# Cached index keys scored in two halves of the array's rows, in place of a matrix of two blocks and zeros

## The chip, the cores and the metric

The kernel runs on one core of a Trainium2 chip. The metric is the device time of one execution in microseconds (us). The engines are TensorE (PE; its weight loads have rows of their own, PEld), VectorE (DVE), ScalarE (ACT), GpSimd (POOL) and SyncE (SP), which here only issues transfers.

## The reference, cut to what matters

The program is one step of a two-layer decoder for a prompt group (1024 tokens) and a sample group (8 sequences of 4 new tokens, each with 8192 cached tokens). In layer 0 every sample query picks 256 cached tokens by an index score, and attends over those alone. The change touches only this score for the cached tokens:

```
def index_scores(qi, wi, ki):
    s = einsum('bthd,bsd->bths', qi, ki) * (IDX_DIM ** -0.5)
    return einsum('bths,bth->bts', relu(s), wi * (IDX_HEADS ** -0.5))

past_ki = cache_kidx[layer, page_table].reshape(Bd, past, IDX_DIM)
```

There are 8 heads (h) of 64 elements (d), 4 queries (t) for each of 8 sequences (b), and one key of 64 elements for a cached token (s). For one sequence every key of 64 elements meets 4 x 8 = 32 query vectors. The kernel leaves out the positive scale factors, which do not alter which scores are largest.

## The kernel before, in words

The program is a row of stages with a barrier between them. The stage at hand is `score_sample`, between the projection of the index queries and keys (`project_rows`, "iq" and "ik") and the stage that picks the 256 best (`select_sample`, together with the projection of "aq", "ak", "av", "bi", "bg"). In the trace it takes the time from some 135 to some 242 us.

The cached keys of one sequence come in 4 jobs, so there are N = 32 jobs. For a job POOL gathers 128 rows of 16 tokens each (1024 elements) by an indirect transfer into one of four buffers of `keys` (L1461). A row of 1024 elements is 8 pairs of tokens. PE turns each pair, 128 x 128, into `ps` banks 0 and 1 or 4 and 5 (`turn`, L1482: 8 transposes), ACT copies them into `keysT` (L1517, two copies), and there a column of 128 rows holds the key of one token of the pair in rows 0 to 63 and the key of the other in rows 64 to 127.

`multiply` (L1490) then makes 8 matmuls, one for each pair. `keysT` is the operand that is loaded into the array (128 rows by 128 columns), and the matrix `iq_blocks` (`bd`) passes through it: 128 rows by 64 columns, with the 32 query vectors in rows 0 to 63 of the first 32 columns and again in rows 64 to 127 of the last 32, and zeros in the rest. So one matmul gives the products of both tokens with all 32 query vectors. All 8 fill one bank of `ps` (2 or 3) with 512 columns.

DVE takes such a bank, keeps what is above zero and multiplies by the head weights into `part` (L1546, 128 x 512), and sums over the heads into `key_scores` (L1550). `multiply(j)` waits for `weighted` of job j - 2, whose bank it fills anew, and for the copies of its own job. PE's order is written out in the loop: `turn(0)`, `turn(1)`, `multiply(0)`, `turn(2)`, `multiply(1)`, and so on to `turn(31)`, `multiply(30)`, `multiply(31)`.

Ahead of the loop PE turns the index queries (L1469, bank 7), DVE copies them into `iq_blocks` (L1532, after it has filled it with zeros in L1523), and PE scores the new tokens' own keys (L1472, bank 6), which DVE weights and sums (L1539, L1541, `new_summed`). After the loop the new tokens' scores are turned (L1500), `key_scores` is turned (L1506) and copied into `found` (L1562).

In the trace each fp32 matmul has two records of PE, and two of PEld: the array is loaded and passed through twice for it. "128*64" in a row stands for 128 rows by 64 columns of the array, the "128x64" behind it for what passes through. A transpose has one record of each.

Elsewhere in the kernel there are matmuls on half of the array's rows, which the rows below show: L1834 (`attend_sample`, heads in turn from rows 0 to 63 and 64 to 127, into two banks) and L921 (`mix_prompt`, the same, with 128 columns loaded).

Of the kernel before, what the change touches and what calls it, by code (L numbers as in the profile page):

```python
# [9 lines left out]
ALU, ACT, AX = mybir.AluOpType, mybir.ActivationFunctionType, mybir.AxisListType  # L10


P = 128
D = 1024
SEQ = 1024
BD, TD = 8, 4
NS = BD * TD
# [3 lines left out]
H, DH = 8, 64  # L21
# [1388 lines left out]
def score_sample(k, ctx, block):  # L1410

    io, ps = k.io, k.ps
    N = BD * 4
    E16 = PAGE // 8
# [3 lines left out]
    keysT = k.sb(ctx, "keysT", [P, 2, 8, P])  # L1418
    part = k.sb(ctx, "part", [P, 2, 8 * 2 * TD * H])
    iq2 = k.sb(ctx, "iq_twice", [NS, H, 2, DH])  # L1420
    bd = k.sb(ctx, "iq_blocks", [P, BD, 2, TD, H])
    wb = k.sb(ctx, "iw_all", [P, NS, H])
    sc = k.sb(ctx, "key_scores", [P, E16, 4, NS])
    newp = k.sb(ctx, "new_part", [NS, NS * H])
    news = k.sb(ctx, "new_scores", [NS, NS])
    newt = k.sb(ctx, "new_turned", [NS, NS])
    newb = k.sb(ctx, "new_bias", [NS, NS])
# [37 lines left out]
    @block.tensor  # L1465
    def _(pe):
        pe.wait_ge(small_landed, 64)
        for h in range(H):
            m = pe.transpose(ps[:, 7, h * NS:(h + 1) * NS], iq2[:, h].rearrange("p a d -> p (a d)"), k.ident[0:NS, 0:NS])  # L1469
        m.then_inc(iq_turned, 1)  # L1470
        pe.wait_ge(blocks_made, 1)
        pe.matmul(ps[0:NS, 6, 0:NS * H].rearrange("p (b q) -> p b q", b=BD), k.ikT[0:DH, SEQ:R],  # L1472
                  bd[0:DH, :, 0].rearrange("p b t h -> p b (t h)"), start=True, stop=True).then_inc(new_scored, 1)

        def turn(j):
            pe.wait_ge(g_landed[j % 4], 16 * (j // 4 + 1))
            for a in range(2):
                if j >= 2:
                    pe.wait_ge(copied, 2 * j + a - 3)
                for e in range(4):  # L1480
                    x = 2 * (4 * a + e) * DH
                    m = pe.transpose(ps[:, 4 * (j % 2) + a, e * P:(e + 1) * P], keys[:, j % 4, x:x + 2 * DH], k.ident[:])  # L1482
                m.then_inc(turned, 1)

        def multiply(j):
            if j >= 2:
                pe.wait_ge(weighted, j - 1)
            pe.wait_ge(copied, 2 * j + 2)
            for e in range(8):
                m = pe.matmul(ps[:, 2 + j % 2, e * 64:(e + 1) * 64], keysT[:, j % 2, e, :],  # L1490
                              bd[:, j // 4].rearrange("p a t h -> p (a t h)"), start=True, stop=True)
            m.then_inc(multiplied, 1)

        for j in range(N + 1):
            if j < N:
                turn(j)
            if j:
                multiply(j - 1)
        pe.wait_ge(new_summed, 1)
        pe.transpose(ps[0:NS, 7, 0:NS], news[:], k.ident[0:NS, 0:NS]).then_inc(new_turned, 1)  # L1500

        pe.wait_ge(reduced, 1)
        for e in range(E16):
            if e % 4 == 0 and e >= 8:
                pe.wait_ge(sc_copied, e // 4 - 1)
            m = pe.transpose(ps[:, 4 + (e // 4) % 2, (e % 4) * P:(e % 4 + 1) * P], sc[:, e].rearrange("p a q -> p (a q)"), k.ident[:])  # L1506
            if e % 4 == 3:
                m.then_inc(sc_turned, 1)
# [10 lines left out]
    @block.vector  # L1519
    def _(dve):  # L1520
        dve.wait_ge(pt_landed, 128)
        dve.tensor_scalar(index[:], pages[:], 8.0, k.part[:, 0:1], ALU.mult, ALU.add).then_inc(indexed, 1)
        dve.memset(bd[:], 0.0)  # L1523
        dve.memset(k.found[:, QUARTER:QUARTER + TD], UNSEEN)
        dve.drain()
        dve.memset(newp[0:1, 0:1], 0.0).then_inc(zeroed, 1)
        dve.wait_ge(iq_turned, 1)
        for a in range(2):
            rows = slice(a * DH, (a + 1) * DH)
            src = ps[rows, 7, 0:H * NS].rearrange("p (h b t) -> p h b t", h=H, b=BD)  # L1530
            for t in range(TD):
                dve.tensor_copy(bd[rows, :, a, t, :], src[:, :, :, t].rearrange("p h b -> p b h"))  # L1532
        dve.drain()
        dve.memset(newp[0:1, 0:1], 0.0).then_inc(blocks_made, 1)

        dve.wait_ge(new_scored, 1)
        dve.wait_ge(small_landed, 64)
        dve.drain()
        dve.scalar_tensor_tensor(newp[:], ps[0:NS, 6, 0:NS * H], 0.0, wb[0:NS].rearrange("p q h -> p (q h)"), ALU.max, ALU.mult)  # L1539
        dve.drain()  # L1540
        dve.tensor_reduce(news[:], newp[:].rearrange("p (q h) -> p q h", h=H), AX.X, ALU.add).then_inc(new_summed, 1)  # L1541
        for j in range(N):
            b, a = j // 4, j % 4
            dve.wait_ge(multiplied, j + 1)
            w = wb[:, b * TD:(b + 1) * TD, :].rearrange("p t h -> p (t h)")
            dve.scalar_tensor_tensor(part[:, j % 2].rearrange("p (e n) -> p e n", n=TD * H),  # L1546
                                     ps[:, 2 + j % 2, :].rearrange("p (e n) -> p e n", n=TD * H), 0.0,
                                     w[:, None, :].broadcast_to([P, E16, TD * H]), ALU.max, ALU.mult).then_inc(weighted, 1)
            dve.drain()
            dve.tensor_reduce(sc[:, :, a, b * TD:(b + 1) * TD], part[:, j % 2].rearrange("p (e t h) -> p e t h", e=E16, h=H),  # L1550
                              AX.X, ALU.add)
        dve.drain()
        dve.memset(newp[0:1, 0:1], 0.0).then_inc(reduced, 1)
        dve.wait_ge(new_turned, 1)
        dve.tensor_tensor(newt[:], ps[0:NS, 7, 0:NS], newb[:], ALU.add)
        dve.drain()
        dve.tensor_reduce(newq[:], newt[:].rearrange("p (b s) -> p s b", b=BD), AX.X, ALU.max).then_inc(new_ready, 1)
        for g in range(4):

            dve.wait_ge(sc_turned, g + 1)  # L1560
            dst = k.found[:, 0:QUARTER].rearrange("p (n e) -> p e n", e=E16)
            dve.tensor_copy(dst[:, 4 * g:4 * g + 4, :], ps[:, 4 + g % 2, :].rearrange("p (e n) -> p e n", n=P)).then_inc(sc_copied, 1)  # L1562
# [1272 lines left out]
```

## Time and profile before

| | |
|---|---|
| median of 3 runs | 3355.28 us (3355.25 to 3357.48) |
| the profiled execution | 3357.43 us, of which its span is 3355.3 us |
| mean granted clock of TensorE | 0.952 of full speed |
| PE busy | 3026.7 us (90%) |
| DVE, ACT, POOL busy | 1705.9, 801.9, 492.2 us |

All durations are from the one profiled execution. PE's busy share over the whole span says little about this stage, where the stretches of the span have to be read apart. Starts and durations of PE overlap: a matmul's record of some 270 ns runs on while the next begin, so the pace is read from starts, or from the length of a group of records divided by its count. PEclk is the share of full clock that was granted (1.00 is 2.4 GHz, 0.50 is 1.2 GHz).

### The profile page before, as it was taken

What the parts mean: (1) busy time and instruction counts of PE and PEld (TensorE: products, weight loads), DVE (VectorE), ACT (ScalarE), POOL (GpSimd) and SP (SyncE); (2) the same over time, 40 slices, a digit from 0 to 9 for tenths busy, and PEclk for the clock granted to TensorE, in tenths of its full rate; (3) what the DMA queues carried; (4) which work ended last, traced back from release to release, by engine and by line L of the source; (5) the groups of instructions that cost most, each with busy time, mean ns of one, the idle gap of its engine ahead of it and who ended that gap; (6) DMA issues with size and microseconds to landing.
All of it is one profiled execution on the core that took longest, in us unless ns stands there. A gap on an engine that the chain in (4) does not pass through costs nothing. (4 is left out here: it accounts for less than half of the span.)

```text
span 3355.3 us, 42147 instructions
## 1 busy us (share of the span) xinstructions
PE 3026.7 (90%) x17344; PEld 2592.3 (77%) x17344; DVE 1705.9 (51%) x2105; ACT 801.9 (24%) x1215; POOL 492.2 (15%) x498
## 2 busy tenths in 40 slices
PE   6889999998778878899999999995499999999998
PEld 3584444576256657899999999894399999999988
DVE  2159983799257654433334333646734333333454
ACT  2231135333135632311111111321211111111232
POOL 1424334434643213000000000000000000000000
PEclk8899999999889988999999999997699999999999
DMA  2251210442631123111111111111011111111011
GB/s 88 67 151 45 86 58 28 124 130 79 196 111 32 33 58 114 56 45 51 38 51 38 51 51 38 40 32 51 26 43 39 51 51 38 51 38 51 26 51 66
DMA packets 160172, 207.63 MB, mean 62 GB/s; under 512 B 17062, under 2 KB 121038, under 8 KB 159965
## 3 DMA queue, kind: packets, MB, share of 16 engines
q1 hardware_dynamic: 144869, 154.24, 14.4%
q0 software_dynamic: 15104, 50.47, 5.1%
q8 instruction: 156, 2.56, 0.3%
q14 instruction: 43, 0.35, 0.0%
HBM read 182.13 MB, written 22.78 MB: 61 GB/s over the span
## 5 line engine op out<-in xcount | busy, mean ns | idle before, releaser
L1982 PE MATMUL ps<-h_split,w_split 128*128 128x352 f32 x7488 | 1218.3, 324 | 17.6 <-DVE w_split L2452 8.2
L1982 PEld LDWEIGHTS ps<-h_split,w_split 128*128 128x128 f32 x7488 | 1208.9, 189 | 24.5 <-issue 12.2
L1982 PE MATMUL ps<-hidden,w_split 128*128 128x352 f32 x3456 | 566.2, 323 | 0.0
L1982 PEld LDWEIGHTS ps<-hidden,w_split 128*128 128x128 f32 x3456 | 558.0, 188 | 0.0
L428 PE MATMUL ps<-w_chunk,hT 128*128 128x512 f32 (+3 forms) x1008 | 401.4, 552 | 27.0 <-DMA w_chunk<-in_w_in 27.0
L428 PEld LDWEIGHTS ps<-w_chunk,hT 128*128 128x128 f32 (+1 forms) x1008 | 169.7, 183 | 231.9 <-issue 199.8
L2490 DVE TENSOR_TENSOR xT<-xT,ps 128x1056 f32<-128x1056 f32 x176 | 220.5, 1253 | 203.1 <-PE ps L1982 202.8
L2469 DVE TENSOR_TENSOR hT<-hT,ps 128x1056 f32<-128x1056 f32 x44 | 55.0, 1254 | 362.5 <-PE ps L1982 362.5
L2343 ACT CAST w_split<-hT 128x2048 fp32r<-128x2048 f32 (+1 forms) x82 | 145.4, 1773 | 388.3 <-PE ps L1982 388.3
L2452 DVE TENSOR_TENSOR w_split<-hT,w_split 128x2048 fp32r<-128x2048 f32 (+1 forms) x82 | 175.0, 2134 | 80.5 <-ACT w_split L2343 79.3
L737 DVE TENSOR_SCALAR_CACHE_REDUCE score_hits<-xT,threshold 128x384 uint8<-128x384 f32 (+2 forms) x198 | 174.2, 942 | 3.2
L2479 DVE TENSOR_TENSOR hT<-hT,ps 128x1056 f32<-128x1056 f32 x44 | 55.2, 1254 | 235.2 <-PE ps L1982 235.2
L2364 ACT ACTIVATE hT<-hT 128x1056 f32<-128x1056 f32 x44 | 47.9, 1088 | 443.0 <-DVE hT L2469 442.8
L2369 ACT CAST hidden<-hT 128x1056 fp32r<-128x1056 f32 x44 | 47.3, 1076 | 422.9 <-DVE hT L2479 422.9
L599 PE MATMUL ps<-hT,w_gate_tile 128*128 128x352 f32 x384 | 124.3, 460 | 1.2 <-DMA w_gate_tile<-in_w_in 1.2
L457 ACT ACTIVATE raw<-ps 128x512 f32<-128x512 f32 (+3 forms) x63 | 34.2, 543 | 316.8 <-PE ps L428 316.8
L497 POOL TENSOR_TENSOR rope_part<-raw,rope 128x512 f32<-128x512 f32 (+3 forms) x72 | 72.7, 1029 | 186.5 <-ACT raw L457 185.3
L1982 PE MATMUL ps<-mix_split,w_out_split 128*128 128x352 f32 x576 | 99.0, 330 | 0.0
L1982 PEld LDWEIGHTS ps<-mix_split,w_out_split 128*128 128x128 f32 x576 | 94.2, 193 | 0.1
L599 PEld LDWEIGHTS ps<-hT,w_gate_tile 128*128 128x128 f32 x384 | 68.1, 191 | 28.5 <-issue 1.5
L1131 DVE COPY_PREDICATED g_att<-g_level,ps 128x512 f32<-128x512 int32 (+1 forms) x67 | 47.9, 714 | 78.2 <-PE ps L975 75.0
L702 POOL TENSOR_TENSOR xT<-xT 128x384 f32<-128x384 f32 (+5 forms) x42 | 70.9, 1688 | 96.7 <-ACT xT L692 93.9
(337 smaller groups left out, 3213.8 us busy)
## 6 DMA issues: line engine op xcount, KB each, us to landing
hT<-in_w_up SPq DMA_DIRECT2D x44, 1024.0 KB, 5.3
hT<-in_w_down SPq DMA_DIRECT2D x22, 1024.0 KB, 4.9
w_chunk<-in_w_in SPq DMA_DIRECT2D x6, 2048.0 KB, 8.5
hT<-in_w_ple_gate SPq DMA_DIRECT2D x16, 512.0 KB, 3.8
x_rows<-in_x_prompt SPq DMA_DIRECT2D x8, 512.0 KB, 4.6
w_gate_tile<-in_w_in SPq DMA_DIRECT2D x8, 512.0 KB, 4.2
w_out_raw<-in_w_out SPq DMA_DIRECT2D x8, 512.0 KB, 4.3
x_rows<-in_x_prompt SPq DMA_DIRECT2D x16, 256.0 KB, 3.0
```

Of the source, the lines that this page charges most:

```text
L428: m = pe.matmul(ps[0:n, j % 4, 0:width[c]], hT[:, d, r * P:r * P + n], w[:, i % 2, d, 0:width[c]], start=d == 0, stop=d == KD - 1)
L497: pool.tensor_tensor(part[0:n, a, 0:cols].rearrange("p (h t d) -> p h t d", h=heads, t=2), v, table[:, a, :, :][:, None, :, :].broadcast_t ...
L599: m = pe.matmul(ps[:, b + g, 0:GC], w[:, i % 2, d, :], hT[:, d, g * GC:(g + 1) * GC], start=d == 0, stop=d == KD - 1)
L702: pool.tensor_tensor(sc, sc, self.relu[:, u % 2, 0:(i + 1) * P], ALU.add).then_inc(self.summed, 1)
L737: dve.tensor_scalar(self.hit(i), mask_of(self.k, i), self.cand[:, n:n + 1].bitcast(F32), None, op, ALU.add, accum_out=self.count[:, n:n + 1])
L1131: dve.copy_predicated(att[0:n, :, 0:n], level[0:n, lvl, 0:n][:, None, :].broadcast_to([n, BH, n]), src).then_inc(placed, 1)
L1982: m = pe.matmul(out, w[a], x[b][:, g * GC:(g + 1) * GC], start=first and i == 0, stop=last and i == 2)
L2343: act.copy(ws[:, slot, 0, 0:cols], raw_flat(k, slot, cols)).then_inc(w_high, 1)
L2452: dve.tensor_tensor(ws[:, slot, 1, 0:cols], raw_flat(k, slot, cols), ws[:, slot, 0, 0:cols].bitcast(F32), ALU.subtract).then_inc(w_ready, 1)
L2469: dve.tensor_tensor(grouped(gate[:, i, :]), grouped(rstd), bank_cols(ps, 3 * i), ALU.mult).then_inc(gate_taken, 1)
L2479: dve.tensor_tensor(grouped(exact), grouped(gate[:, i, :]), bank_cols(ps, 3 * i), ALU.mult).then_inc(drained, 1)
L2490: dve.tensor_tensor(x, x, bank_cols(ps, 3 * (d % 2)), ALU.add).then_inc(drained, 1)
```

## The change

The matrix with zeros is gone. `iq_turned` (`iqt`) holds the 32 query vectors of a sequence once in rows 0 to 63 and once in rows 64 to 127, with 32 columns for a sequence. For each pair of tokens `multiply` makes two matmuls in place of one: one with rows 0 to 63 of `keysT` and `iq_turned`, one with rows 64 to 127, each 64 rows by 128 columns loaded and 32 columns passed through. The first of a pair goes to bank 2 or 3, the second to bank 6 or 7, each with 256 columns. DVE's L1546 becomes two instructions of 128 x 256 that write the two halves of `part`, interleaved as before, so L1550 stays as it is. As banks 6 and 7 are used in the first two jobs, `multiply(0)` and `multiply(1)` wait for `new_summed`; the transpose of the new scores goes to bank 0. The fill with zeros (L1523) is gone.

```diff
-    bd = k.sb(ctx, "iq_blocks", [P, BD, 2, TD, H])
+    iqt = k.sb(ctx, "iq_turned", [P, BD, TD, H])
...
         pe.matmul(ps[0:NS, 6, 0:NS * H].rearrange("p (b q) -> p b q", b=BD), k.ikT[0:DH, SEQ:R],
-                  bd[0:DH, :, 0].rearrange("p b t h -> p b (t h)"), start=True, stop=True).then_inc(new_scored, 1)
+                  iqt[0:DH].rearrange("p b t h -> p b (t h)"), start=True, stop=True).then_inc(new_scored, 1)
...
         def multiply(j):
             if j >= 2:
                 pe.wait_ge(weighted, j - 1)
+            else:
+                pe.wait_ge(new_summed, 1)
             pe.wait_ge(copied, 2 * j + 2)
             for e in range(8):
-                m = pe.matmul(ps[:, 2 + j % 2, e * 64:(e + 1) * 64], keysT[:, j % 2, e, :],
-                              bd[:, j // 4].rearrange("p a t h -> p (a t h)"), start=True, stop=True)
+                for a in range(2):
+                    rows = slice(a * DH, (a + 1) * DH)
+                    m = pe.matmul(ps[:, 2 + 4 * a + j % 2, e * TD * H:(e + 1) * TD * H], keysT[rows, j % 2, e, :],
+                                  iqt[rows, j // 4].rearrange("p t h -> p (t h)"), start=True, stop=True)
             m.then_inc(multiplied, 1)
...
         pe.wait_ge(new_summed, 1)
-        pe.transpose(ps[0:NS, 7, 0:NS], news[:], k.ident[0:NS, 0:NS]).then_inc(new_turned, 1)
+        pe.transpose(ps[0:NS, 0, 0:NS], news[:], k.ident[0:NS, 0:NS]).then_inc(new_turned, 1)
...
-        dve.memset(bd[:], 0.0)
...
             for t in range(TD):
-                dve.tensor_copy(bd[rows, :, a, t, :], src[:, :, :, t].rearrange("p h b -> p b h"))
+                dve.tensor_copy(iqt[rows, :, t, :], src[:, :, :, t].rearrange("p h b -> p b h"))
...
-            dve.scalar_tensor_tensor(part[:, j % 2].rearrange("p (e n) -> p e n", n=TD * H),
-                                     ps[:, 2 + j % 2, :].rearrange("p (e n) -> p e n", n=TD * H), 0.0,
-                                     w[:, None, :].broadcast_to([P, E16, TD * H]), ALU.max, ALU.mult).then_inc(weighted, 1)
+            both = part[:, j % 2].rearrange("p (e s n) -> p e s n", s=2, n=TD * H)
+            for s in range(2):
+                x = dve.scalar_tensor_tensor(both[:, :, s, :], ps[:, 2 + 4 * s + j % 2, 0:8 * TD * H].rearrange("p (e n) -> p e n", e=8), 0.0,
+                                             w[:, None, :].broadcast_to([P, 8, TD * H]), ALU.max, ALU.mult)
+            x.then_inc(weighted, 1)
             dve.drain()
```

The order of the work is otherwise as before on every engine.

## Rows read from the trace of the kernel before

**Rows 1.** Busy time by stretch; count of instructions in brackets.

```profile
core 0: us, PE busy (x) PEld busy (x) DVE busy (x) ACT busy (x) POOL busy (x), PEclk, DMA share, GB/s
190.00:200.00 10.00, 10.00 (x94) 10.00 (x93) 5.39 (x8) 4.30 (x8) 3.75 (x4) 1.00 0.67 206
250.00:260.00 10.00, 3.28 (x4) 1.51 (x5) 9.71 (x7) 0.00 (x0) 0.00 (x0) 0.51 1.02 373
```

**Rows 2.** Groups by line and shape, 130 to 245 us: busy us, mean ns, idle before.

```profile
L1490 PE MATMUL ps<-iq_blocks,keysT 128*128 128x64 f32 x512 | 60.6, 272 | 0.0
...
L1517 ACT COPY keysT<-ps 128x512 f32<-128x512 f32 x64 | 34.6, 588 | 64.1 <-PE ps L1482 64.1
...
L1546 DVE SCALAR_TENSOR_TENSOR part<-ps,iw_all 128x512 f32<-128x512 f32 x32 | 22.1, 692 | 39.0 <-PE ps L1490 39.0
L1550 DVE TENSOR_REDUCE key_scores<-part 128x64 f32<-128x512 f32 x32 | 22.0, 686 | 2.9
...
L1539 DVE SCALAR_TENSOR_TENSOR new_part<-ps,iw_all 32x256 f32<-32x256 f32 x1 | 0.4, 412 | 1.2 <-PE ps L1472 1.2
```

**Rows 3.** Timeline, weight loads of one job: start us, length us of the group.

```profile
190.45 1.86 PEld L1490 LDWEIGHTS ps<-iq_blocks,keysT 128*128 128x128 f32 x16
...
192.18 0.92 PEld L1482 LDWEIGHTS ps<-ident,keys 128*128 128x128 f32 x8
...
193.06 1.86 PEld L1490 LDWEIGHTS ps<-iq_blocks,keysT 128*128 128x128 f32 x16
```

**Rows 4.** Timeline, half-row matmuls of L921, two narrow stretches and one wider.

```profile
957.31 0.27 PE L933 MATMUL ps<-ident,xT 128*128 128x128 f32 x1
...
957.51 0.49 PE L921 MATMUL ps<-kT,qT 64*128 64x128 f32 x4
...
957.51 0.19 PEld L921 LDWEIGHTS ps<-kT,qT 64*128 64x128 f32 x2 [0.17 <-issue]
...
957.62 0.19 PEld L921 LDWEIGHTS ps<-kT,qT 64*128 64x128 f32 x2
```

**Rows 5.** Groups by line and shape: L1834 and, with 32 columns loaded, L975.

```profile
L975 PE MATMUL ps<-g_uq,g_uk 128*32 128x32 f32 x16 | 0.9, 199 | 0.0
...
L1834 PE MATMUL ps<-qT,kT 64*32 64x32 f32 x16 | 0.6, 238 | 1.1 <-PEq L124 1.1
```

**Rows 6.** Timeline of L1834, then of L975's last short matmuls.

```profile
618.53 0.64 PE L1834 MATMUL ps<-qT,kT 64*32 64x32 f32 x16 [1.07 <-PEq L124]
...
1215.87 0.44 PE L975 MATMUL ps<-g_uq,g_uk 128*32 128x32 f32 x8
...
1216.24 0.74 PEld L1021 LDWEIGHTS ps<-g_val,g_ker 128*128 128x128 f32 x6
```

**Rows 7.** Busy time and clock: the loop's start, L1834's stretch, L1030's two.

```profile
150.44:153.90 3.46, 3.46 (x17) 3.46 (x17) 0.82 (x2) 1.76 (x3) 0.94 (x1) 0.50 0.83 298
...
618.40:619.20 0.80, 0.64 (x16) 0.50 0.00 0
...
1239.70:1242.80 3.10, 3.10 (x8) 1.00 0.00 0
1242.90:1246.20 3.30, 2.93 (x5) 0.50 0.56 159
```

**Rows 8.** Timeline, what PE and DVE do around 1240 and ahead of the loop.

```profile
1239.72 4.09 PE L1030 MATMUL ps<-probT,g_ker 32*128 32x512 f32 x8
...
144.34 0.48 DVE L1523 MEMSET iq_blocks<- 128x512 f32 x1
...
151.11 0.41 DVE L1541 TENSOR_REDUCE new_scores<-new_part 32x32 f32<-32x256 f32 x1
...
153.69 2.03 PEld L1490 LDWEIGHTS ps<-iq_blocks,keysT 128*128 128x128 f32 x16
```

**Rows 9.** Timeline, the loop's end and the next stage's first matmuls.

```profile
236.09 0.69 DVE L1546 SCALAR_TENSOR_TENSOR part<-ps,iw_all 128x512 f32<-128x512 f32 x1 [0.32 <-PE ps L1490]
...
237.77 0.86 PEld L1506 LDWEIGHTS ps<-ident,key_scores 128*128 128x128 f32 x8 [1.70 <-DVE new_part L1553]
...
256.72 18.54 PE L428 MATMUL ps<-w_chunk,hT 128*128 128x512 f32 x39 [15.21 <-DMA w_chunk<-in_w_in]
```

More of the change, by code:

```diff
@@ L1554, in _ @@
         dve.wait_ge(new_turned, 1)
-        dve.tensor_tensor(newt[:], ps[0:NS, 7, 0:NS], newb[:], ALU.add)
+        dve.tensor_tensor(newt[:], ps[0:NS, 0, 0:NS], newb[:], ALU.add)
         dve.drain()
```

## The prediction

> **What bounds the kernel now.** I read the busy time by stretch first. In the middle of the loop PE and its weight loads are busy in all 10.00 us of ten, at full clock, while DVE is busy in 5.39, ACT in 4.30 and POOL in 3.75 [rows 1]. The groups by line say the same from the other side: no idle time stands before L1490 on PE, while DVE's L1546 waited 39.0 us in 32 times for it, and ACT waited 64.1 us for the transposes [rows 2]. So this stage lasts as long as PE's instructions in it, and whatever PE gains or loses moves the end of the stage. Behind the stage is a barrier, then a projection that waits for its weights, while PE runs little and the clock is at half in most of the time [rows 1, 9]. All of that moves along with the end of the stage and hides nothing.
>
> What is PE bound by inside? The timeline of the weight loads gives the pace: the 16 loads of a `multiply` go from 190.45 to 192.18, which is 1.73 us or 0.108 each, the 8 of a `turn` from 192.18 to 193.06, 0.88 us or 0.110 each, and the job's period is 2.61 us [rows 3]. A pass of `multiply` has 64 columns passing through and one of `turn` has 128, yet the pace is the same. So `multiply` does not wait for the columns that pass through. It waits for the load of 128 columns. The zeros of `iq_blocks`, which the change takes away, cost nothing here.
>
> **The change part by part.**
>
> *The loads of the two halves.* Before, `multiply` has 16 loads of 128 rows by 128 columns. Now it has 32 of 64 rows by 128 columns, 16 on each half of the rows. Their cost depends on two things. Is a load of half the rows shorter? And do the halves run side by side? L921 answers both. Its first two half-row loads begin together at 957.51 (two records of 0.18 to 0.19 us within a length of 0.19), the next two together at 957.62 [rows 4]. So the halves run at the same time, and one load of 64 rows by 128 columns still takes 0.11 us. L1834 shows the same for a longer row of alternate heads: 16 passes in 0.64 us with a mean of 0.238, so 0.40 us for 15 steps, or 0.027 each [rows 5, 6]. The clock there was at half [rows 7], and even so issue would be no limit to 32 passes in 1.73 us, 0.054 each. I take 16 x 0.108 = 1.73 us for `multiply`, as before. The bounds are 32 x 0.027 = 0.86 us, if a half-row load were as short as L1834's with its 32 columns, and 32 x 0.108 = 3.46 us, if the halves did not overlap. I am at the row with the same 128 columns.
>
> *The switch between whole and half rows.* This is the new cost. `turn` uses the whole array, `multiply` now halves. In steady work the next weight load is done while the last matmul passes through, so starts are 0.11 apart. In [rows 4] the last whole-row matmul starts at 957.31, and the first half-row load only at 957.51: 0.20 us later, and its matmul comes after that load. In steady work that load would have begun with the matmul at 957.31 or just behind it. Worked through for a job: `turn` has its first load at 0, matmuls from 0.107 at 0.109 each, the last at 0.87, and the load of `multiply` at 0.87 + 0.20 = 1.07. Before it was 0.88. That is 0.19 us for the way in. For the way out the matmul is short: 32 columns. The nearest row is L975 with 32 columns loaded: 8 passes of 0.44 us with a mean of 0.199, so the last starts at 1216.11, and the next load on the whole array at 1216.24, 0.13 later [rows 5, 6]. `multiply` then has its last matmul at 0.107 + 15 x 0.108 = 1.73 us, and the next load at 1.86 against 1.73 before. That is 0.13 us. Sum: 0.32 us for a job, a period of 2.93 us. The loop goes 31 times into the halves and 30 times out to a `turn` (the last two `multiply` stand together, and behind them L1500 was on a smaller part of the array already). 31 x 0.19 + 30 x 0.13 = 9.8 us. Bounds: nothing, if the switch is taken in the shadow of loads pulled ahead, and 61 x 0.20 = 12.2 us plus 31 x 0.11 = 3.4, if every switch costs a full wait and one more exposed load: 0 to 15.6 us. A gain is excluded here, since before there is no switch at all.
>
> The Trainium skill says of it, in "TensorEngine Tiling (Array Packing)", section "Key Properties", that a change of tiling mode (not of the tile alone) drains TensorE. It names no price. By that rule alone each of the 61 switches costs something; the 0.20 us in [rows 4] agrees with it.
>
> *DVE.* One instruction of 128 x 512 at 0.692 becomes two of 256 columns. The nearest row is L1539, 256 columns in 0.412 us [rows 2]. So 2 x 0.412 + some 0.08 between them = 0.90, 0.21 more. With L1550's 0.686 and the gaps (0.1 each) DVE has some 1.8 us of work in a period of 2.93. It stays ahead; PE waits for `weighted` of a job two back. The cover is 1.1 us. Only behind the last `multiply` does nothing cover it: the row of the end goes from 236.09 (L1546) over L1550 to L1506 at 237.77 [rows 9], and there it is 0.2 us more. Without the cover it would be 32 x 0.2 = 6.7 us.
>
> *Before the loop.* The fill with zeros (0.48 us at 144.34) stood while PE waited for its transfers until after it, and hid behind them; gone it gives nothing. The eight copies stay, into other strides: 0, between -0.1 and 0.1. The new wait for `new_summed` comes true at 151.52 (151.11 + 0.41), while the first `multiply` starts at 153.69 [rows 8]: nothing. Behind that wait on PE is the whole loop, so it would cost whatever it exceeds 2.2 us. The bank for the last small transpose has long been read. ACT's two copies (2 x 0.588 of 2.93) and POOL's gathers (0.94 each by 3.75 for 4 in [rows 1]) have more room than before.
>
> *Sum.* 9.8 + 0.2 = 10.0 us. Against the profiled execution, 3357.43 us with a span of 3355.3, that is 3367.4 us. That execution lay 2.15 us above the median of the runs, 3355.28; my forecast for a median is 3355.28 + 10.0 = 3365.3 us. I put its own range at 3362 to 3369, which takes the switch from 0.20 to 0.43 us a job and 1 us for later stretches in which the clock comes up earlier or later.
>
> **The rivals.**
>
> *The clock falls in the loop.* PE at L1030 shows what may happen: 3.10 us of 3.10 busy at full clock with matmuls on 32 of the 128 rows, and then the granted clock is 0.50 while it still works [rows 7, 8]. The new `multiply` uses half the rows at a time, and only 32 columns pass. Against it: each job still has 8 full transposes, and the halves run together. Also for it: the loop starts at half clock (17 matmuls in 3.46 us, 0.204 each), and must come up [rows 7]; the 16 transposes at the start, before any half-row matmul, are the same as before, and behind them it had come up. At half clock a job is 24 x 0.204 = 4.9 us and 0.6 for the switches, 5.5 against 2.61, so 31 x 2.9 = 90 us: some 3445 us. Chance 9%.
>
> *The halves do not overlap in a long row.* L921 shows only two passes on each half behind each other. If a queue order kept the two halves apart, `multiply` would be 3.46 us: 32 x 1.73 = 55 us on top of 10, 3420 us. L1834 with 16 passes at 0.027 speaks against it. Chance 6%. A smaller form is a pace of a load plus a short pass, 0.108 + 0.027 = 0.135: 16 x 0.027 x 32 = 14 us more, 3379 us. Chance 6%.
>
> *Faster: the load was not the bound with half rows.* If a load of half rows took half the time in a long row, `multiply` would be 0.87 us, which saves 0.87 a job from the point on at which the loads of both halves together take less than 1.41 us (that is 1.73 less the 0.32 of the switches). Net 0.55 x 31 = 17 us less: 3338 us. The 0.11 us between the loads of L921 [rows 4] speaks against it. Chance 4%. The Trainium skill, "TensorEngine Tiling (Array Packing)", section "Theoretical Speedup", gives up to twice the speed where the contracted dimension is at most 64; that rule would make this rival the forecast. No row here bears it out for a kernel that had already filled the other rows with a second token.
>
> *No change to be measured: switches mostly hidden.* If loads on the halves are pulled ahead of the last transposes, only the way out costs, 30 x 0.13 = 4 us: 3359 us. [Rows 4] show the load 0.20 us late with PE otherwise free to take it, against this. Chance 9%.
>
> **How the numbers follow.** The forecast has 66%, the rivals 9, 6, 6, 4 and 9 in 100. A change under 0.2%, 6.7 us, I count as none; that is about what a measurement of this kernel can tell. The forecast is 10.0 us over, and in some 2 of its 66 parts it would come out under 6.7. So slower 66 - 2 + 21 = 85%, the same 11%, faster 4%. For the range I leave out the faster case, the clock and the full serial case (19%) and take in the rest: 3359 to 3380 us.
>
> **What would show it.** In the profile after: the load of L1494 in a `multiply` spans 1.7 to 1.8 us for 32 loads; the period of a job is 2.93 us; between the last transpose and the first half-row load stand 0.20 us; the idle time of PEld in the loop is put down to issue, some 10 us in all or a bit less; PE still has hardly an idle time in its own rows, since a matmul's record covers 0.27 us; DVE's L1551 or thereabouts takes 0.41 us. The stretch of the loop at 1.00 clock says that the clock held. I am wrong if the period is 2.6 (switches hidden), 2.1 (loads shorter), 3.4 (pace of load plus pass) or 4.7 us and over (no overlap, or half clock).

## The result and the profile after

| | before | after |
|---|---|---|
| median of 7 runs | 3355.85 us (3355.25 to 3362.57) | 3369.99 us (3364.70 to 3447.20) |
| ratio, 95% interval | | 1.0029 (1.0018 to 1.0039) |
| profiled execution, its span | 3357.43, 3355.3 us | 3364.70, 3362.9 us |
| mean granted clock of that execution | 0.952 | 0.951 |

The change makes the kernel slower by 0.29%, some 10 us. That ratio leaves out two of the seven runs after, which took 3447.20 and 3444.76 us with a mean granted clock of 0.927 and 0.928; cold_halves below bears on why. The median of the other five is 3367.39 us.

The timeline of PE's weight loads in the kernel after, over one job (start, length of the group), answers to [rows 3]:

```profile
190.76 1.86 PEld L1494 LDWEIGHTS ps<-iq_turned,keysT 64*128 64x128 f32 x32 [0.17 <-DVE part L1551]
192.66 0.86 PEld L1482 LDWEIGHTS ps<-ident,keys 128*128 128x128 f32 x8
193.69 1.86 PEld L1494 LDWEIGHTS ps<-iq_turned,keysT 64*128 64x128 f32 x32 [0.17 <-DVE part L1551]
```

The job's period is 193.69 - 190.76 = 2.93 us; before it was 2.61. A `multiply` takes 1.90 us to the next `turn` (1.73 before), and a `turn` 1.03 us to the next `multiply` (0.88 before). There are 32 loads in 1.86 us now, in the same stretch as 16 before, so they go in pairs. The idle 0.17 us ahead of each `multiply` is put down to DVE's L1551, but DVE had long finished with the bank, and the same 0.17 stands under "issue" in the first jobs. I read it as the switch of the array from whole to half rows. The last matmuls before each of the two switches of a job, one by one from the same trace:

```profile
192.45 0.28 PE L1494 MATMUL ps<-iq_turned,keysT 64*128 64x32 f32 x2
...
193.49 0.27 PE L1482 MATMUL ps<-ident,keys 128*128 128x128 f32 x1
```

The last matmuls on half rows start at 192.45, and the next load on whole rows at 192.66. The last whole-row transpose starts at 193.49, and the next load on half rows at 193.69. So the load comes some 0.20 us behind the start of the last matmul both ways; in the kernel before, the load and that matmul start together (both at 192.18 and at 193.06).

The groups by line and shape, 130 to 252 us, answer to [rows 2]:

```profile
L1494 PE MATMUL ps<-iq_turned,keysT 64*128 64x32 f32 x1024 | 63.0, 274 | 0.0
L1494 PEld LDWEIGHTS ps<-iq_turned,keysT 64*128 64x128 f32 x1024 | 59.6, 188 | 5.2 <-DVE part L1551 4.8 <-issue 0.3
...
L1551 DVE SCALAR_TENSOR_TENSOR part<-ps,iw_all 128x256 f32<-128x256 f32 x64 | 24.2, 419 | 46.5 <-PE ps L1494 46.5
L1555 DVE TENSOR_REDUCE key_scores<-part 128x64 f32<-128x512 f32 x32 | 21.9, 686 | 2.9
```

Loads of 64 rows have a record of 0.188 us where those of 128 rows had 0.192. DVE waits for PE longer than before (46.5 against 39.0 us), so its longer row costs nothing inside the loop.

The busy time by stretch answers to [rows 1] and [rows 7], the timeline at the end to [rows 9]:

```profile
149.30:152.40 3.10, 3.10 (x15) 0.50 0.82 312
152.70:162.70 10.00, 10.00 (x143) 1.00 0.68 210
190.00:200.00 10.00, 10.00 (x136) 1.00 0.61 189
```

```profile
244.36 0.76 DVE L1551 SCALAR_TENSOR_TENSOR part<-ps,iw_all 128x256 f32<-128x256 f32 x2 [0.25 <-PE ps L1494]
...
246.10 1.57 PEld L1510 LDWEIGHTS ps<-ident,key_scores 128*128 128x128 f32 x8 [1.77 <-DVE new_part L1558]
...
265.26 3.58 PE L428 MATMUL ps<-w_chunk,hT 128*128 128x512 f32 x4 [14.95 <-DMA w_chunk<-in_w_in]
```

I take as the loop's length the time from the first `turn` to the turning of `key_scores`: 150.44 to 237.77 before, 87.3 us, and 149.22 to 246.10 after, 96.9 us. So the loop is 9.6 us longer. The spans differ by 7.6 us, since in the execution after the stage began 1.3 us earlier, and what comes behind 265.26 was 0.9 us shorter. The loop's length is the better measure of the change in one execution, and the table below gives it for every kernel.

| kernel | loop, us | clock at full in the loop | time, us (runs) |
|---|---|---|---|
| before | 87.3 | from 154.0 to its end | 3355.85 (7) |
| after | 96.9 | from 152.5 | 3369.99 (7) |
| one_half | 172.9 | 153.2 to 156.6 | 3448.19 (1) |
| halves_apart | 254.8 | 153.5 to 156.9 | 3530.13 (1) |
| dve_split | 87.2 | from 153.2 | 3352.43 (1) |
| two_jobs | 134.1 | in pieces | 3410.93 (5) |
| cold_halves | 179.8 | never | 3451.95 (4) |
| cold_whole | 93.8 | from 164.5 | 3373.76 (4) |
| warm_halves | 95.4 | all of it | 3370.64 (5) |
| warm_whole | 85.8 | all of it | 3358.90 (11) |
| all_halves_warm | 132.9 | to 160.1 | 3406.80 (4) |
| small_loaded | 86.4 | from 153.9 | 3357.50 (11) |
| halves_wide_warm | 76.4 | all of it | 3345.94 (6) |
| cold_halves_wide | 181.4 | never | 3455.93 (4) |

The times were not all taken on the same chip. Beside them the kernel before had a median of 3359.62 us (one_half to two_jobs, 9 runs), 3358.73 (cold_halves to warm_whole, 15), 3359.33 (all_halves_warm and small_loaded, 15) and 3358.07 (the two wide ones, 10). The loops and clocks are those of one profiled execution each.

### The profile page after: what moved, and what is told of

It reads as the page before. It is cut to its first block and busy times, and to the rows that moved or that the text cites. A ratio compares the mean times of both kernels' runs of the same rounds, so it can differ in the third digit from the quotient of the medians.

```text
span 3362.9 us, 43204 instructions
## 1 busy us (share of the span) xinstructions
PE 3038.5 (90%) x17856; PEld 2596.7 (77%) x17856; DVE 1706.7 (51%) x2136; ACT 801.9 (24%) x1215; POOL 492.6 (15%) x498
## 3 DMA queue, kind: packets, MB, share of 16 engines
q8 instruction: 160, 2.62, 0.3%
## 5 line engine op out<-in xcount | busy, mean ns | idle before, releaser
L428 PE MATMUL ps<-w_chunk,hT 128*128 128x512 f32 (+3 forms) x1008 | 401.2, 552 | 26.4 <-DMA w_chunk<-in_w_in 26.4
L428 PEld LDWEIGHTS ps<-w_chunk,hT 128*128 128x128 f32 (+1 forms) x1008 | 169.6, 183 | 231.3 <-issue 199.7
```

Source lines behind the costliest of these rows:

```text
L428: m = pe.matmul(ps[0:n, j % 4, 0:width[c]], hT[:, d, r * P:r * P + n], w[:, i % 2, d, 0:width[c]], start=d == 0, stop=d == KD - 1)
```

## The experiments

**one_half.** The loop over the halves, `for a in range(2)` in `multiply`, becomes `range(1)`, and DVE reads the first half's bank twice.

> Leaves out the matmuls on rows 64 to 127, so one of two tokens is not scored (DVE reads the first half's bank twice in its place). Theory (the two halves run beside each other, and the load of 128 columns is the pace): nothing is gained by leaving one half out. 16 loads of multiply span 1.8 us, the job's period stays 2.93 us at full clock, and the loop some 97 us. Rival (the halves share something and one half alone would be quicker): a period clearly under 2.93, down to 2.1 us. If the clock is at half in the loop, the period is some 5.6 us under both, and the loads' pace 0.21 in place of 0.11 us.

The timeline of the weight loads of one_half, first at full clock and then at half clock, and below it that of cold_halves, which has both halves and was at half clock as well:

```profile
153.28 1.86 PEld L1494 LDWEIGHTS ps<-iq_turned,keysT 64*128 64x128 f32 x16 [0.27 <-issue]
155.18 0.86 PEld L1482 LDWEIGHTS ps<-ident,keys 128*128 128x128 f32 x8
...
194.03 3.48 PEld L1494 LDWEIGHTS ps<-iq_turned,keysT 64*128 64x128 f32 x16 [0.33 <-issue]
197.58 1.57 PEld L1482 LDWEIGHTS ps<-ident,keys 128*128 128x128 f32 x8
199.48 3.48 PEld L1494 LDWEIGHTS ps<-iq_turned,keysT 64*128 64x128 f32 x16 [0.33 <-issue]
```

```profile
195.14 3.49 PEld L1494 LDWEIGHTS ps<-iq_turned,keysT 64*128 64x128 f32 x32 [0.33 <-issue]
198.69 1.57 PEld L1482 LDWEIGHTS ps<-ident,keys 128*128 128x128 f32 x8
200.59 3.49 PEld L1494 LDWEIGHTS ps<-iq_turned,keysT 64*128 64x128 f32 x32 [0.33 <-issue]
```

16 loads on one half take 3.48 us, 32 on both take 3.49, and both periods are 5.45 us. The second half costs nothing. With one half left out the granted clock was at 1.00 only from 153.2 to 156.6, so at full clock there is one job alone: there 16 loads on one half take 1.90 us (153.28 to 155.18), as the 32 on both did in the changed kernel.

**halves_apart.** The two loops of `multiply` change places.

```diff
-            for e in range(8):
-                for a in range(2):
+            for a in range(2):
+                for e in range(8):
...
```

> All 8 matmuls on rows 0 to 63 first, then all 8 on rows 64 to 127, in place of pairs. Theory (the halves overlap because instructions of both stand next to each other in PE's order, and starts of matmuls keep near to that order): multiply becomes 32 loads of 0.108, 3.5 us, the job's period 4.7 us at full clock, some 54 us more than the changed kernel. Rival (PE takes loads from far ahead in its queue and order does not matter): the period stays 2.93 us and the time within 3 us of the changed kernel's.

At full clock, the timeline of halves_apart:

```profile
153.67 3.23 PEld L1494 LDWEIGHTS ps<-iq_turned,keysT 64*128 64x128 f32 x32 [0.24 <-issue]
156.94 1.14 PEld L1482 LDWEIGHTS ps<-ident,keys 128*128 128x128 f32 x6
```

`multiply` takes 3.27 us against 1.90, so the overlap rests on halves that take turns in the order. The theory was nearly right: the sum of 3.46 was not reached, as the second half begins some passes before the first is done. Then, at 156.9, the clock fell for the rest of the loop, and the whole came 170 us above the kernel before.

**dve_split.** Only DVE's part, from one bank.

```diff
...
+            pair = ps[:, 2 + j % 2, :].rearrange("p (e s n) -> p e s n", s=2, n=TD * H)
+            for s in range(2):
+                x = dve.scalar_tensor_tensor(both[:, :, s, :], pair[:, :, s, :], 0.0,
...
```

> The kernel before with only DVE's part of the change: its instruction of 128 x 512 becomes two of 128 x 256 from the same bank. Theory (DVE has cover): the two take 0.76 us a job together in place of 0.69, the period stays 2.61 us, the end of the loop moves by under 0.2 us, the whole by under 0.3. Rival (DVE's longer row is part of the cost): a period over 2.61 us, up to 6 us in all.

```profile
191.88 0.76 DVE L1549 SCALAR_TENSOR_TENSOR part<-ps,iw_all 128x256 f32<-128x256 f32 x2 [1.08 <-PE ps L1490]
192.73 0.69 DVE L1553 TENSOR_REDUCE key_scores<-part 128x64 f32<-128x512 f32 x1
194.50 0.76 DVE L1549 SCALAR_TENSOR_TENSOR part<-ps,iw_all 128x256 f32<-128x256 f32 x2 [1.08 <-PE ps L1490]
```

The period is 2.62 us and the loop 87.2 us, with 1.08 us of idle time on DVE a job. DVE's part costs nothing. (Its one run, 3352.43 us, is 4.1 us below the lowest of the nine of the kernel before beside it. The loop is not shorter, and a single run can't say more.)

**two_jobs.** Two `turn` and then two `multiply` together, four buffers of `keysT`.

```diff
-        for j in range(N + 1):
+        for j in range(0, N + 2, 2):
             if j < N:
                 turn(j)
+                turn(j + 1)
             if j:
+                multiply(j - 2)
                 multiply(j - 1)
...
```

> The changed kernel with two turns and then two multiplies together, and four buffers of keysT: half as many switches between whole and half rows. Theory (each way in costs 0.19 and each way out 0.13 us): two jobs take 2 x 2.61 + 0.32 = 5.54 us in place of 5.86, and the loop is 16 x 0.32 = 5 us shorter than in the changed kernel, some 3361 us as against 3366. Rival (the cost is not in the switch but in the half-row passes): two jobs still take 5.86 us, and nothing is gained.

The timeline of two_jobs while it was at full clock, and its clock in three stretches:

```profile
156.74 3.65 PEld L1494 LDWEIGHTS ps<-iq_turned,keysT 64*128 64x128 f32 x64 [0.17 <-issue]
160.43 1.73 PEld L1482 LDWEIGHTS ps<-ident,keys 128*128 128x128 f32 x16
162.33 4.00 PEld L1494 LDWEIGHTS ps<-iq_turned,keysT 64*128 64x128 f32 x64 [0.17 <-issue]
```

```profile
160.50:165.30 4.80, 4.80 (x71) 1.00 0.70 229
166.00:169.00 3.00, 3.00 (x19) 0.50 0.35 131
190.00:200.00 10.00, 10.00 (x82) 0.52 0.30 87
```

The first two jobs take 162.33 - 156.74 = 5.59 us against 5.86 for two of the changed kernel: one pair of switches less gives 0.27 us back, near the 0.32 expected. The gain is lost many times over: the clock fell at 165.6, rose again at 169.0, and went on rising and falling to the end of the loop. The order of the same passes is all that was changed. The ratio to before is 1.0157 (1.0143 to 1.0171). My expectation of 3361 us had left the clock out.

**cold_halves and cold_whole.** One more `multiply` between `turn(0)` and `turn(1)`, in each kernel's own form; here that of cold_halves.

```diff
+        turn(0)
+        pe.wait_ge(new_summed, 1)
+        for e in range(8):
+            for a in range(2):
+                rows = slice(a * DH, (a + 1) * DH)
+                pe.matmul(ps[:, 2 + 4 * a, e * TD * H:(e + 1) * TD * H], k.ident[rows, :],
+                          iqt[rows, 0].rearrange("p t h -> p (t h)"), start=True, stop=True)
...
```

> The changed kernel with one extra multiply (of the identity matrix, result overwritten) between turn(0) and turn(1), while the clock is still at half. So the loop's start is no longer 16 whole-row transposes in a row. The two times near 3446 of the changed kernel are explained by a theory: if the clock has not come up at the loop's start, the mix of whole-row transposes and half-row passes of 32 columns never brings it up, and the whole loop goes at half pace, 31 x 2.7 = 84 us more. Then all runs of this kernel lie at 3445 to 3455 us, with PEclk 0.50 all through the loop. Rival (those two times come from elsewhere, such as transfers or another part of the kernel): this one lies at 3366 to 3372 plus 4 us for the added multiply, the clock up in the loop.

> The kernel before with the same addition: one extra multiply in its own form (128 rows, 64 columns) between turn(0) and turn(1), at half clock. Theory: the old mix brings the clock up soon even if it did not come up at the start, so the whole is 3355 + 4 for the added multiply + up to 10 us for a later rise: 3359 to 3370 us. Rival (any start without 16 transposes in a row leaves the clock at half): 3435 us and over, as the old loop at half pace would take 84 us more too.

The stretches of PE, first of cold_halves, then of cold_whole:

```profile
150.00:160.00 10.00, 10.00 (x78) 0.50 0.51 159
190.00:200.00 10.00, 10.00 (x78) 0.50 0.37 105
```

```profile
150.00:160.00 10.00, 9.95 (x45) 0.50 0.57 187
160.00:170.00 10.00, 10.00 (x74) 0.78 0.48 146
190.00:200.00 10.00, 10.00 (x94) 1.00 0.71 208
```

PE is busy in ten of ten microseconds in both, and yet the clock stays at 0.50 through the whole loop in the one and comes up at 164.5 in the other. The four runs of cold_halves lie together (3451.20 to 3456.43 us, mean granted clock 0.925 to 0.928). So the same mix of `turn` and `multiply` ran at 1.00 for 92 us in the kernel after, where the clock had come up ahead of it, and at 0.50 for 180 us here, where it had not. The old mix came up by itself.

This is the likely account of the two runs at 3447.20 and 3444.76 us. The added `multiply` takes 3.6 us at half clock, so cold_halves without it is at some 3448 us, and the mean granted clocks agree (0.927 and 0.928). None of the 56 runs of the kernel before is above 3364.44 us, so what happened in them came with the change. But no trace of those two runs is kept, so it is argued and not shown, and one thing stays open: whether the clock never came up in them, or came up and fell again, as in one_half, which had it at 1.00 for 3.4 us only and took 3448.19 us. (cold_whole is 15 us above before; its loop accounts for 6.5 of them, the rest lies behind the loop and is left open.)

**warm_halves and warm_whole.** Transposes of the identity matrix where PE waits ahead of the loop.

```diff
+        def fill(n):
+            for i in range(n):
+                pe.transpose(ps[:, 0, (i % 4) * P:(i % 4 + 1) * P], k.ident[:], k.ident[:])
+
+        fill(96)
         pe.wait_ge(small_landed, 64)
...
         m.then_inc(iq_turned, 1)
+        fill(12)
```

> The changed kernel with some 112 whole-row transposes of the identity matrix (into a bank that is not in use) put where PE waits ahead of the loop, so that the clock is up when the loop starts. Theory: no run near 3446 us, all at 3361 to 3368 us, some 1.7 us less than the changed kernel's usual time as the first 16 transposes go at 0.11 in place of 0.22 us. The clock stays up in the loop, period 2.93 us. Rival (the clock falls within the loop, however it starts): runs near 3446 us still come, or the profile shows PEclk 0.50 in the loop.

> The kernel before with the same transposes put ahead of its loop. Theory: 1.5 to 2 us less than before, 3353 to 3355 us, as the loop's first 16 transposes go at full pace; the period stays 2.61 us. Rival (the transposes delay the gathers or the new tokens' scores): the same time as before or more.

The loops became 1.5 us shorter each (95.4 and 85.8 us), as expected. But 96 transposes were too many and put off the start of the loop, from some 13.7 us behind the page table's transfer to 15.9 us, and so nothing was gained: 1.0002 (0.9993 to 1.0011) for warm_whole, 1.0039 (1.0025 to 1.0053) for warm_halves. None of five runs of warm_halves (3366.65 to 3376.67) was near 3446 us. That fits the theory, but five runs against two in seven prove little by themselves. The clock was at 1.00 through the profiled loop, which says no more than that this one execution held it. The two loops also show that the change costs 9.6 us with the clock up from the start.

**all_halves_warm.** The transposes in halves of rows too, so that no switch is left in the loop.

```diff
-                    m = pe.transpose(ps[:, 4 * (j % 2) + a, e * P:(e + 1) * P], keys[:, j % 4, x:x + 2 * DH], k.ident[:])
+                    for r in range(2):
+                        rows = slice(r * DH, (r + 1) * DH)
+                        m = pe.transpose(ps[:, 4 * a + r, (e % 4) * DH:(e % 4 + 1) * DH], keys[rows, j % 4, x:x + 2 * DH], k.ident[rows, rows])
...
```

> The changed kernel, warmed as warm_halves is, with the transposes of turn in two halves of rows as well (each 64 rows by 128 columns loaded, 64 columns through it), so that nothing in the loop switches between whole and half rows. Theory (the 0.32 us a job are the two switches and nothing else): no gap between the loads of turn and multiply, 24 load steps of 0.108 or a period of 2.61 us at full clock and 24 x 0.213 = 5.1 us at half clock (against 5.45 in cold_halves). Few whole-row instructions are left, so I expect the clock to fall and the whole to come out near 3355 + 80 = 3435 us. Rival (half-row passes cost more by themselves): a gap stays between turn and multiply, with 2.93 and 5.45 us. Rival on the clock (it is up at the start and stays): some 3357 us.

The timeline of all_halves_warm while at full clock and then at half clock, and two of its stretches:

```profile
155.13 0.66 PEld L1491 LDWEIGHTS ps<-ident,keys 64*128 64x128 f32 x16
155.70 1.87 PEld L1503 LDWEIGHTS ps<-iq_turned,keysT 64*128 64x128 f32 x32
157.41 0.66 PEld L1491 LDWEIGHTS ps<-ident,keys 64*128 64x128 f32 x16
157.99 1.87 PEld L1503 LDWEIGHTS ps<-iq_turned,keysT 64*128 64x128 f32 x32
...
203.05 3.54 PEld L1503 LDWEIGHTS ps<-iq_turned,keysT 64*128 64x128 f32 x32
206.32 1.12 PEld L1491 LDWEIGHTS ps<-ident,keys 64*128 64x128 f32 x16
207.32 3.54 PEld L1503 LDWEIGHTS ps<-iq_turned,keysT 64*128 64x128 f32 x32
```

```profile
155.00:160.00 5.00, 5.00 (x110) 1.00 0.82 279
190.00:200.00 10.00, 10.00 (x120) 0.50 0.37 109
```

There is no idle time in these rows, and `multiply` takes 1.71 us (155.70 to 157.41): without the switch the half-row passes cost what the whole-row passes did. What I had not expected: `turn` takes 0.57 us in place of 0.88, so the period is 2.28 us, less than the 2.61 of the kernel before. At half clock it is 4.27 us (203.05 to 207.32), where I had expected 5.1, for the same reason: `multiply` takes 3.27 us, and `turn` 1.00. But the clock fell at 160.1 though it had been up at the start, and the whole was 1.4% slower than before.

**small_loaded.** The operands of `multiply` changed over.

```diff
-            for e in range(8):
-                m = pe.matmul(ps[:, 2 + j % 2, e * 64:(e + 1) * 64], keysT[:, j % 2, e, :],
-                              bd[:, j // 4].rearrange("p a t h -> p (a t h)"), start=True, stop=True)
+            for u in range(2):
+                m = pe.matmul(ps[:, 2 + j % 2, :], bd[:, j // 4, u].rearrange("p v a t h -> p (v a t h)"),
+                              keysT[:, j % 2, 4 * u:4 * u + 4, :].rearrange("p e n -> p (e n)"), start=u == 0, stop=u == 1)
...
```

> The kernel before with the operands of multiply changed over: two matmuls that load 128 columns of query vectors (one of two blocks and zeros for each four pairs) and pass the 512 columns of four turned pairs through, in place of eight that load 128 columns of keys. DVE's two instructions keep their shape, but what they sum is then in another order, so the picked tokens are others: it measures the pace alone, and leaves out the sum over heads that such a layout would need. Theory (the loop is bound by 24 loads of 128 columns a job): 4 passes of 512 columns at some 0.215 us, 0.86 in place of 1.73 us; the period goes to 1.75 us and the whole to some 3355 - 27 = 3329 us. Rival (DVE's 1.5 us or the gathers, which ran at 200 GB/s before and would need 300, take over): the period stops at 1.9 to 2.6 us with idle time on PE behind keys, and 0 to 22 us are gained.

```profile
195.83 0.30 PEld L1490 LDWEIGHTS ps<-keysT,iq_blocks 128*128 128x128 f32 x2
...
196.37 0.19 PEld L1490 LDWEIGHTS ps<-keysT,iq_blocks 128*128 128x128 f32 x1 [0.24 <-issue]
...
196.80 0.19 PEld L1490 LDWEIGHTS ps<-keysT,iq_blocks 128*128 128x128 f32 x1 [0.24 <-issue]
```

The period is 2.59 us (195.83 to 198.42) and nothing is gained, 0.9996 (0.9987 to 1.0005). My expectation had the wrong price: a pass of 512 fp32 columns takes 0.43 us (196.37 to 196.80), not 0.215. That is 0.84 ns for a column, the same as for a column of the loaded operand (0.108 us for 128). So it does not matter which of the two is long, and 4 x 0.43 = 1.72 us is the old 1.73. Neither of my two accounts is confirmed by it. The price could have been read in the kernel before, where fp32 columns pass 512 at a time at full clock:

```profile
279.40 7.03 PE L428 MATMUL ps<-w_chunk,hT 128*128 128x512 f32 x16
```

With a mean record of some 0.60 us the 15 steps take 6.43 us, 0.43 each.

**halves_wide_warm and cold_halves_wide.** 64 columns through each half, the same 32 twice.

```diff
-                                  iqt[rows, j // 4].rearrange("p t h -> p (t h)"), start=True, stop=True)
+                                  iqt[rows, j // 4].rearrange("p t h -> p (t h)")[:, None, :].broadcast_to([DH, 2, TD * H]),
+                                  start=True, stop=True)
...
```

> All of the loop in halves of rows, as all_halves_warm, but 64 columns pass through in multiply in place of 32 (the 32 query vectors twice; DVE reads the first 32 of each 64), and 26 fewer warming transposes. At full clock all_halves_warm had a period of 2.29 us (from 155.13 to 157.41), below the 2.61 of the kernel before, before its clock fell at 160.1. Theory (multiply's pace is the load, 0.108, so 64 columns cost no time; and the clock falls because too little of the array works): the period stays 2.29 us, the clock stays up through the loop, the loop is 75 us long and the whole some 10 us less than the kernel before, 3346 to 3351 us. Rival (the clock falls whatever passes through, as soon as only halves are used): PEclk 0.50 in most of the loop, 3400 us and over.

> cold_halves with 64 columns through each half in place of 32 in the loop's multiplies, all else the same. Theory (the clock does not come up in cold_halves because of how little passes through): with twice the columns it comes up within the first jobs, the period is then 2.93 us as in the changed kernel, and the whole takes 3370 to 3385 us in place of 3452. Rival (half rows as such, or the switches, keep the clock down): 3452 us again, PEclk 0.50 through the loop.

The timeline and a stretch of halves_wide_warm:

```profile
191.30 0.63 PEld L1491 LDWEIGHTS ps<-ident,keys 64*128 64x128 f32 x16
191.85 1.87 PEld L1503 LDWEIGHTS ps<-iq_turned,keysT 64*128 64x128 f32 x32
193.59 0.63 PEld L1491 LDWEIGHTS ps<-ident,keys 64*128 64x128 f32 x16
```

```profile
190.00:200.00 10.00, 10.00 (x214) 10.00 (x210) 6.54 (x14) 4.95 (x10) 4.54 (x5) 1.00 0.78 236
```

The period is 2.29 us with 64 columns as it was with 32, and the clock stayed up to the loop's end. The loop is 76.4 us long, 10.9 less than before, and the kernel beats both: 3345.94 us, ratio to before 0.9966 (0.9954 to 0.9978). It differs from all_halves_warm in the 64 columns and in 26 fewer warming transposes; as the clock had come up ahead of the loop in both (at 139.9 and 139.6), I put its staying up down to the columns. The same doubling does not bring the clock up from half: cold_halves_wide, whose transposes are on whole rows, stayed at 0.50 and 3455.93 us. The rival was right there. How halves_wide_warm would run without the warming ahead of its loop no run shows.

## Why the prediction was right, point by point

- **PE bounds the stage, and the load of 128 columns is the pace of `multiply`.** Shown: a load of half the rows takes as long (32 in 1.86 us), and one half alone takes as long as both (3.48 and 3.49 us at half clock). The pace was 0.111 rather than 0.108. small_loaded adds that the passing columns are paid at the same rate, so the old 64 columns had been free only because they are fewer than 128. That it is the loaded columns, and no fixed price of a pass, the kernel before shows in L428, with 72 columns passing, 128 and then 32 loaded, and the clock at 1.00:

```profile
128.87 1.90 PE L428 MATMUL ps<-w_chunk,hT 128*128 128x72 f32 x16
...
130.81 1.19 PE L428 MATMUL ps<-w_chunk,hT 128*32 128x72 f32 x16
```

  With mean records of 0.273 and 0.228 us that is 0.108 for a pass with 128 columns loaded and 0.064 with 32.
- **One argument for it did not hold.** I had read the equal pace of `turn` (0.110) and `multiply` (0.108) as the same limit, the load. For `turn` it is not: in halves, with as many columns loaded and 64 passing in place of 128, a pair of transposes takes 0.071. The kernel before had a hint of it, with whole and short transposes at half clock, both with 128 columns loaded:

```profile
146.87 0.92 PEld L1469 LDWEIGHTS ps<-ident,iq_twice 32*128 32x128 f32 x8 [12.61 <-DMA new_bias<-in_c_newbias]
...
150.44 3.27 PEld L1482 LDWEIGHTS ps<-ident,keys 128*128 128x128 f32 x16 [0.81 <-DMA keys<-in_cache_kidx,index]
```

  That is 0.115 each with 32 columns passing, and 0.204 with 128. The conclusion for `multiply` was right, but the equal paces were a coincidence.
- **The zeros cost nothing.** Shown by the same rows: 64 columns or 32, the period is 2.29 and 2.28 us.
- **The switch, 0.19 in and 0.13 out, 0.32 a job.** The sum was exact (2.93 us), the parts were 0.15 and 0.17: 1.03 against 0.88, and 1.90 against 1.73. That the errors of the parts cancel is luck. The 0.20 us of the way in held, but the way out has the same 0.20 behind its last matmul, not 0.13 as read from L975, whose loads have 32 columns. Behind a switch the passes came sooner than I had worked out, which made up for it: the last transpose starts 0.83 us after the first load of its `turn` (192.66 to 193.49), not 0.87, and the last matmul of a `multiply` 1.69 after (190.76 to 192.45), not 1.73. Of the some 10 us of idle loads that I expected under issue, 5.2 us stand in the rows, most of them under DVE: the way out leaves no gap between the records of the loads. That it is the switch is shown from two sides: one pair of switches less gave 0.27 us back (two_jobs), and without any the `multiply` is back at 1.71 us (all_halves_warm). The gap also doubles to 0.33 us at half clock.
- **DVE, 0.2 us at the end alone.** It was 0.07: the two instructions take 0.76 us together, as the second starts before the first has ended its record; I had 0.90. dve_split shows that nothing comes of it in the loop.
- **Ahead of the loop nothing.** In the profile after no wait for `new_summed` shows: the first `multiply` begins at 152.68, and `new_summed` was done at 150.30.
- **The sum.** 10.0 us were forecast. The loop grew by 9.6, and 0.29% of 3355.85 is 9.7 us. The medians differ by more: 11.5 us with the two long runs left out, 14.1 with them. That the median of all seven lies in the range at all is in part luck as well, since with four such runs out of seven in place of two it would have been near 3445 us.
- **The clock as a rival, 9%, 90 us.** The price was right: 3445 us was written, 3447.20 and 3444.76 came, in two runs of seven, and the 5.5 us of a job at half clock is 5.45 in cold_halves. The mechanism is the likely one but was not traced in those two runs. Seven runs cannot say how much too small 9% was. I had argued that the 16 transposes at the start bring the clock up as before. In the kernel before a late rise was made good by the loop itself (cold_whole); with the change it was not (cold_halves). So the step "behind them it had come up", read from one execution, was taken for certain when it was not.
- **No overlap in a long row, 6%.** Refuted by the loads in pairs; halves_apart shows that it would have been so, nearly, in another order of the same instructions.
- **Faster with half rows, 4%.** Not for `multiply`. For the transposes it is partly true (0.57 against 0.88 us), which I did not think of, and which the switch hides as long as only one of the two is in halves.

## What to carry to other kernels

Before zeros are taken out of an operand, look which operand sets the pace: if starts are as far apart as the loads of the other operand, the zeros are free, and splitting the rows adds a switch of the array each way (0.32 us for both here) for no gain. Where rows are split, split everything in the loop, put the halves in turns in the order, and read the granted clock of the loop: this kernel gained 0.34% only with all of that, with the clock brought up ahead of the loop and 64 columns passing through each half. And a change to what the array does should be timed often, since one profile may show the clock up where two runs in seven lose 80 us. Last, two groups of instructions at the same pace need not have the same limit: look for a row in which only one of the two sizes differs.

## What the runs showed of the hardware that I had not expected

- One and the same loop ran at either clock with PE busy in 10.00 of 10.00 us: at 1.00 to its end in the kernel after, at 0.50 to its end in cold_halves. What differed was whether the clock had come up before the first `multiply`.
- Transposes on halves of rows, 64 columns through each, go at 0.57 us for 8 pairs, 0.071 each, where whole ones take 0.88, 0.110 each, with as many columns loaded.
- Matmuls on the other half begin before the first half's row is done when they stand far behind it in the order, but only for the last few passes: 3.27 us for 32 loads, between 1.90 in turns and 3.46 in sum.
- From the start of the last matmul to the next load are 0.20 us at a switch, into half rows and out of them.
- The profile named DVE as the releaser of a 0.17 us gap that is PE's own switch; the same gap in kernels at half clock is 0.33 us and is put down to issue.
